# Key choice of an expert layer: 80 candidate pairs, fp16 one-hots and earlier gate exponentials

### What is the reference?

```python
def block(xb):
    q = (xb @ w_q).reshape(PEER_BLOCK, PEER_HEADS, 2, PEER_D_KEY // 2)
    s = jnp.einsum('thcd,cnd->thcn', q, sub_keys).astype(F32)
    s1, i1 = lax.top_k(s[:, :, 0], PEER_TOPK)
    s2, i2 = lax.top_k(s[:, :, 1], PEER_TOPK)
    cand_s = (s1[..., :, None] + s2[..., None, :]).reshape(PEER_BLOCK, PEER_HEADS, n_cand)
    cand_e = (i1[..., :, None] * PEER_N_KEYS + i2[..., None, :]).reshape(PEER_BLOCK, PEER_HEADS, n_cand)
    top_s, top_pos = lax.top_k(cand_s, PEER_TOPK)
    experts = jnp.take_along_axis(cand_e, top_pos, axis=-1)
    gate = jax.nn.softmax(top_s, axis=-1)
    act = jax.nn.gelu(jnp.einsum('thkd,td->thk', u_tab[experts], xb).astype(F32))
    return jnp.einsum('thk,thkd->td', (gate * act).astype(xb.dtype), v_tab[experts])
```

### Which lines change?

The sums of two sorted lists of 16 are cut to 80 pairs: the first row whole (16), rows 1 to 7 in their first eight columns (56), and the first column of rows 8 to 15 (8). The searches then run over 80 columns, and `places` turns a place in this layout back into row and column. The one-hots hold four places interleaved in fp16, are multiplied by an fp16 table of the keys, and are summed by adding halves (32, 16, 8, 4 columns of keys and places) instead of a reduction. The column counts given to `pace` are new, and `EXP_AT` goes from 28 to 21.

```diff
@@ -49,6 +49,7 @@
 EARLY = 12
 PH = 8
 TOPK = 16
+CAND = TOPK + 7 * 8 + 8
 SR = PH * NS
 TT = [(0, 128), (128, 128), (256, 8)]
 NEG = -1e30
@@ -79,7 +80,7 @@
 NGROUP = NSETS // GROUP_S
 LEAD_U = P - NGROUP * GROUP_U
 TURN_AT = 51
-EXP_AT = 28
+EXP_AT = 21
 
 
 def values_at(n):
@@ -369,10 +370,12 @@
         S2 = A(4 * P, 4, P)
         v16 = A(2 * 16 * TOPK, 2, 16, TOPK)
         i16u = A(2 * 16 * TOPK).bitcast(U32).rearrange("p (i g k) -> p i g k", i=2, g=16)
-        i16f = A(2 * 16 * TOPK, 2, 16, TOPK)
-        cand = A(2 * 256, 2, 256)
-        cand2 = A(2 * 256, 2, 256)
-        eqs = [A(PH * 256, PH, 256) for _ in range(2)]
+        cand = A(2 * CAND, 2, CAND)
+        cand2 = A(2 * CAND, 2, CAND)
+        eqs = [A(PH * 128).bitcast(F16).rearrange("p (g n) -> p g n", n=64) for _ in range(2)]
+        tabs = [A(PH * 32).bitcast(F16).rearrange("p (h n u) -> p h n u", h=PH, u=4) for _ in range(2)]
+        abh = A(2 * P).bitcast(F16).rearrange("p (i k n) -> p i k n", i=2, k=2)
+        top_low = A(P)
         ts16 = A(2 * PH * TOPK, 2, PH, TOPK)
         posu = A(2 * PH * TOPK).bitcast(U32).rearrange("p (i g k) -> p i g k", i=2, g=PH)
         abu = A(2 * 2 * P).bitcast(U32).rearrange("p (i two n) -> p i two n", i=2, two=2)
@@ -381,9 +384,6 @@
         smax = A(2 * PH, 2, PH, 1)
         qb = [A(NP_), A(NP_)]
 
-        key_of = lambda i, k: i16f[:, i].rearrange("p (h two) k -> p h two k", two=2)[:, :, k, :
-                                                   ].unsqueeze(2).broadcast_to([P, PH, TOPK, TOPK])
-        eq_rows = lambda e: e.rearrange("p h (a b) -> p h a b", a=TOPK)
 
         assert top[0] <= FIXED, (top[0], FIXED)
         top[0] = OH_AT
@@ -393,8 +393,9 @@
         v16s = A(2 * TOPK, 2, TOPK)[0:SR]
         i16su = A(2 * TOPK)[0:SR].bitcast(U32).rearrange("p (k n) -> p k n", k=2)
         i16sf = A(2 * TOPK, 2, TOPK)[0:SR]
-        cands = A(256)[0:SR]
-        cands2 = A(256)[0:SR]
+        cands = A(CAND)[0:SR]
+        cands2 = A(CAND)[0:SR]
+        lows = A(TOPK)[0:SR]
         eqss = [A(256, TOPK, TOPK)[0:SR] for _ in range(2)]
         ts16s = A(TOPK)[0:SR]
         posus = A(TOPK)[0:SR].bitcast(U32)
@@ -1708,72 +1709,103 @@
                 own(last)
                 pace(n)
 
+            def pair_sums(out, first, second, shape):
+
+                d = len(shape)
+                tt(out[..., 0:TOPK], first[..., 0:1].broadcast_to(shape + [TOPK]), second, ALU.add)
+                tt(out[..., TOPK:TOPK + 56].rearrange("p i (a b) -> p i a b" if d == 2 else "p (a b) -> p a b", b=8),
+                   first[..., 1:8].unsqueeze(d + 1).broadcast_to(shape + [7, 8]),
+                   second[..., 0:8].unsqueeze(d).broadcast_to(shape + [7, 8]), ALU.add)
+                return tt(out[..., TOPK + 56:CAND], first[..., 8:TOPK], second[..., 0:1].broadcast_to(shape + [8]), ALU.add)
+
             def choose_head(h, pace):
 
                 top16([(v16[:, i, 2 * h + k], i16u[:, i, 2 * h + k], S[:, i, 2 * h + k], S2[:, 2 * i + k])
                        for i in range(2) for k in range(2)], pace)
-                shape = [P, TOPK, TOPK]
-                for i in range(2):
-                    last = tt(cand[:, i].rearrange("p (a b) -> p a b", a=TOPK),
-                              v16[:, i, 2 * h].unsqueeze(2).broadcast_to(shape),
-                              v16[:, i, 2 * h + 1].unsqueeze(1).broadcast_to(shape), ALU.add)
-                own(last)
-                pace(2 * 400)
+                first, second = v16[:, :, 2 * h], v16[:, :, 2 * h + 1]
+                own(pair_sums(cand, first, second, [P, 2]))
+                pace(400)
                 top16([(ts16[:, i, h], posu[:, i, h], cand[:, i], cand2[:, i]) for i in range(2)], pace)
 
             def choose_samples(pace):
 
                 top16([(v16s[:, k], i16su[:, k], Ss[:, k], Ss2[:, k]) for k in range(2)], pace)
-                shape = [SR, TOPK, TOPK]
-                own(tt(cands.rearrange("p (a b) -> p a b", a=TOPK), v16s[:, 0].unsqueeze(2).broadcast_to(shape),
-                       v16s[:, 1].unsqueeze(1).broadcast_to(shape), ALU.add))
+                own(pair_sums(cands, v16s[:, 0], v16s[:, 1], [SR]))
                 pace(400)
                 top16([(ts16s, posus, cands, cands2)], pace)
 
+            def places(a, b, part):
+
+                own(v.scalar_tensor_tensor(part, a, 9.0, b, ALU.is_ge, ALU.mult))
+                own(tt(b, b, part, ALU.subtract))
+                own(v.scalar_tensor_tensor(part, a, -1.0, part, ALU.add, ALU.add))
+                v.tensor_scalar(a, a, 1.0, 8.0, ALU.is_equal, ALU.mult)
+                own(v.tensor_scalar(part, part, 0.0, None, ALU.max))
+                own(tt(b, b, a, ALU.add))
+                return v.tensor_copy(a, part)
+
             def gates(pace):
 
                 for i in range(2):
-                    v.tensor_copy(i16f[:, i], i16u[:, i])
                     best, pos = ts16[:, i], posu[:, i].rearrange("p h k -> p (h k)")
                     own(v.tensor_copy(smax[:, i], best[:, :, 0:1]))
                     tt(best, best, smax[:, i].broadcast_to([P, PH, TOPK]), ALU.subtract).then_inc(gate_in, 1)
-                    v.tensor_scalar(abu[:, i, 0, :], pos, 4, None, ALU.logical_shift_right)
-                    own(v.tensor_scalar(abu[:, i, 1, :], pos, 15, None, ALU.bitwise_and))
+                    v.tensor_scalar(abu[:, i, 0, :], pos, 3, None, ALU.logical_shift_right)
+                    own(v.tensor_scalar(abu[:, i, 1, :], pos, 7, None, ALU.bitwise_and))
                     own(v.tensor_copy(abf[:, i], abu[:, i]))
-                    pace(1200)
+                    own(places(abf[:, i, 0, :], abf[:, i, 1, :], top_low))
+                    v.tensor_copy(abh[:, i], abf[:, i])
+                    pace(1500)
                 v.tensor_copy(i16sf, i16su)
                 own(v.tensor_copy(smaxs, ts16s[:, 0:1]))
                 tt(ts16s, ts16s, smaxs.broadcast_to([SR, TOPK]), ALU.subtract).then_inc(gate_in, 1)
-                v.tensor_scalar(abus[:, 0], posus, 4, None, ALU.logical_shift_right)
-                own(v.tensor_scalar(abus[:, 1], posus, 15, None, ALU.bitwise_and))
+                v.tensor_scalar(abus[:, 0], posus, 3, None, ALU.logical_shift_right)
+                own(v.tensor_scalar(abus[:, 1], posus, 7, None, ALU.bitwise_and))
                 own(v.tensor_copy(abfs, abus))
-                pace(600)
+                own(places(abfs[:, 0], abfs[:, 1], lows))
+                pace(900)
+                few = keys8[:, 0:TOPK, :].rearrange("p n u -> p (n u)")
+
+                def table(i, k):
+                    return v.tensor_copy(tabs[k], i16u[:, i].rearrange("p (h two) n -> p h two n", two=2)[:, :, k, :
+                                                                      ].unsqueeze(3).broadcast_to([P, PH, TOPK, 4]))
 
                 def one_hot(i, k):
-                    return tt(eqs[k].rearrange("p h (a b) -> p (h a) b", a=TOPK),
-                              abf[:, i, k, :].unsqueeze(2).broadcast_to([P, P, TOPK]),
-                              C("iota")[:, 0:TOPK].unsqueeze(1).broadcast_to([P, P, TOPK]), ALU.is_equal)
+                    return tt(eqs[k].rearrange("p g (n u) -> p g n u", u=4),
+                              abh[:, i, k, :].rearrange("p (g u) -> p g u", u=4).unsqueeze(2).broadcast_to([P, 32, TOPK, 4]),
+                              few.rearrange("p (n u) -> p n u", u=4).unsqueeze(1).broadcast_to([P, 32, TOPK, 4]), ALU.is_equal)
 
                 def keys(i, k):
-                    return tt(eq_rows(eqs[k]), eq_rows(eqs[k]), key_of(i, k), ALU.mult)
-
-                def take(i, k):
-                    return v.tensor_reduce(sel[:, i, k, :], eqs[k].rearrange("p h (a b) -> p (h a) b", a=TOPK), AX.X,
-                                           ALU.add)
+                    rows = eqs[k].rearrange("p (h g) n -> p h g n", h=PH)
+                    return tt(rows, rows, tabs[k].rearrange("p h n u -> p h (n u)").unsqueeze(2).broadcast_to([P, PH, 4, 64]),
+                              ALU.mult)
+
+                def fold(k, n):
+                    return tt(eqs[k][:, :, 0:n], eqs[k][:, :, 0:n], eqs[k][:, :, n:2 * n], ALU.add)
+
+                def chosen(i, k):
+                    return tt(sel[:, i, k, :].rearrange("p (g u) -> p g u", u=4), eqs[k][:, :, 0:4], eqs[k][:, :, 4:8], ALU.add)
 
                 for i in range(2):
-                    one_hot(i, 0)
-                    pace(2190)
-                    own(one_hot(i, 1))
-                    pace(2190)
-                    keys(i, 0)
-                    pace(2190)
-                    own(keys(i, 1))
-                    pace(2190)
-                    take(i, 0)
-                    pace(2190)
-                    own(take(i, 1))
-                    pace(2190)
+                    for k in range(2):
+                        table(i, k)
+                        last = one_hot(i, k)
+                        if k == 0:
+                            pace(1600)
```

(14 more changed lines are left out.)

### What did one profiled run look like?

One profiled execution on the slowest core, in us unless ns is written; L12 is line 12 of the kernel. 1 busy time (PEld: TensorE's weight loads), 2 busy tenths in 40 slices (PEclk: granted clock), 3 DMA queues, 4 the chain that ended last, 5 costly groups with the idle time before them and its releaser, 6 DMA issues.

```text
span 2637.8 us, 54662 instructions
## 1 busy us (share of the span) xinstructions
PE 2579.1 (98%) x19336; PEld 2280.9 (86%) x19336; DVE 1788.1 (68%) x3581; ACT 1311.9 (50%) x2640; POOL 257.2 (10%) x359
## 2 busy tenths in 40 slices
PE   8988899999999999999999999999999999999998
PEld 6777689999998887877799999978999999888786
DVE  4735569968897555553677777738996889655554
ACT  1344224457776444443455555522446777544443
POOL 0035100000000100000013333310000000100000
PEclk9999999999999999999999999999999999999999
DMA  5321044554445656557013333323555444565653
GB/s 174 119 72 36 16 144 161 178 174 153 160 153 176 223 188 213 188 183 252 21 30 92 92 92 90 93 93 124 172 175 166 160 153 160 194 208 188 215 190 121
DMA packets 112868, 382.08 MB, mean 145 GB/s; under 512 B 17465, under 2 KB 21818, under 8 KB 112130
## 3 DMA queue, kind: packets, MB, share of 16 engines
q1 hardware_dynamic: 94706, 324.40, 37.1%
q0 software_dynamic: 17936, 54.67, 6.8%
HBM read 373.94 MB, written 5.06 MB: 144 GB/s over the span
## 4 chain that ended last, share of the span: by engine, by line
PE 91%; DVE 5%; issue 1%; ACT 1%; DMA 0%; DVEq 0%; POOL 0%; SPq 0%; ACTq 0%; POOLq 0%
PE ps L827 90%; DVE arena L1632 2%; DVE ring_lo L1632 1%; ACT arena L2430 1%; DVE arena L1636 1%; DVE arena L1761 1%; PE ps L1171 0%; PE ps L893 0%; PE ps L1176 0%; ACT L2430 0%; DVE arena L1647 0%; DMA cst<-in_consts 0%; DVE xbuf L1632 0%; ACT w_hi L2430 0%; DVE arena L1650 0%
## 5 line engine op out<-in xcount | busy, mean ns | idle before, releaser
L1632 DVE TENSOR_TENSOR ring_lo<-ring,w_hi 128x1024 fp32r<-128x1024 f32 x512 | 625.8, 1225 | 413.8 <-ACT w_hi L2430 409.0
L2430 ACT ACTIVATE arena<-ps 128x256 f32<-128x256 f32 (+24 forms) x995 | 411.1, 431 | 750.4 <-PE ps L827 689.0
L2430 ACT ACTIVATE w_hi<-ring 128x1024 fp32r<-128x1024 f32 x512 | 542.4, 1059 | 364.3 <-PE ps L827 353.8
L827 PE MATMUL ps<-x_hi,w_hi 128*128 128x264 f32 x2048 | 592.0, 289 | 2.9 <-DVE ring_lo L1632 2.9
L827 PE MATMUL ps<-x_hi,ring_lo 128*128 128x264 f32 x2048 | 581.7, 284 | 0.0
L827 PE MATMUL ps<-x_lo,w_hi 128*128 128x264 f32 x2048 | 581.7, 284 | 0.0
L827 PE MATMUL ps<-w_hi,h_lo 128*128 128x512 f32 x1024 | 406.5, 397 | 0.0
L827 PE MATMUL ps<-w_hi,h_hi 128*128 128x512 f32 x1024 | 403.8, 394 | 1.1 <-issue 1.1
L827 PE MATMUL ps<-ring_lo,h_hi 128*128 128x512 f32 x1024 | 401.0, 392 | 0.0
L827 PEld LDWEIGHTS ps<-x_hi,w_hi 128*128 128x128 f32 x2048 | 386.3, 189 | 4.3 <-issue 4.3
L827 PEld LDWEIGHTS ps<-x_lo,w_hi 128*128 128x128 f32 x2048 | 386.2, 189 | 0.0
(11 more groups left out here) (176 smaller groups left out, 2551.7 us busy)
## 6 DMA issues: line engine op xcount, KB each, us to landing
ring<-in_wstream SPq DMA_DIRECT2D x608, 512.0 KB, 3.3
arena<-in_cache_t POOLq DMA_DIRECT2D x128, 128.0 KB, 2.3
arena<-in_cache_n POOLq DMA_DIRECT2D x128, 128.0 KB, 2.3
arena<-in_mla_w POOLq DMA_DIRECT2D x1, 3072.0 KB, 10.3
arena<-in_state POOLq DMA_DIRECT2D x4, 512.0 KB, 4.0
out_wkv_s<-arena POOLq DMA_DIRECT2D x4, 512.0 KB, 4.6
arena<-in_cache_t SPq DMA_DIRECT2D x128, 16.0 KB, 1.8
arena<-in_consts SPq DMA_DIRECT2D x1, 1536.0 KB
```

What stands on the lines that cost most here:

```text
L827: return nc.tensor.matmul(out, lhsT, rhs, start=start, stop=stop, **kw)
L1632: return v.tensor_tensor(out, a, b, op)
L2430: return nc.scalar.activation(out, in_, func, **kw)
```

### How fast was the old version?

| | |
|---|---|
| time, median of 3 runs | 2642.7 us (2641.64 to 2644.8) |
| profiled execution, span | 2637.8 us |
| TensorE (PE) busy | 2579.1 us, 98% |
| weight loads (PEld) busy | 2280.9 us, 86% |
| VectorE (DVE) busy | 1788.1 us, 68% |
| ScalarE (ACT) busy | 1311.9 us, 50% |
| GpSimd (POOL) busy | 257.2 us, 10% |
| chain that ended last, by engine | PE 91%, DVE 5%, issue 1%, ACT 1% |
| its largest line | PE ps L827 90% |
| mean granted TensorE clock | 0.994 |

### What happened to the run time?

The edit cost 0.68% of the run time.

| | before | after |
|---|---|---|
| time, median of 4 runs each | 2643.75 us (2641.64 to 2647.28) | 2661.34 us (2657.9 to 2666.04) |
| ratio, 95% interval | | 1.0068 (1.0055 to 1.0081) |
| profiled execution, span | 2637.8 us | 2656.3 us |
| VectorE busy | 1788.1 us | 1744.8 us |
| TensorE busy | 2579.1 us | 2587.7 us |

The kernel is 17.6 us slower with 43 us less VectorE work. The prediction had the direction; the time lies above its range, which ended at 2656 us.

A forecast was written before the change was run, and what follows sets the result against it. TensorE was taken to bound the expert stage, waiting for VectorE's subtractions. VectorE's lag, 9.0 us against 5.3 before, was to add about 4 us per layer, 8 us in all: 2651 us, predicted as 2650.5, range 2642 to 2656.

The forecast's parts named there:

- the direction: Whole kernel: slower by over 0.2%, chance 0.65; within 0.2% 0.27, faster by over 0.2% 0.08.
- strongest other way: VectorE: dependent small steps and folds run nearer counted columns, 4 us less work per half, old stalls vanish: 2639 us.
- a search saves counted columns as well as time: Key choice: searches save pace counts and time, so heads 5 to 7 stay level with TensorE; work per subtraction inside `gates` matters.
- The work inside `gates`: VectorE in `gates`: 28.8 + 12 x 1.22 = 43.4 us for 12 tiles that TensorE eats in 34.4, 9.0 us behind.
- the part ahead of the one-hots: `places` in `gates`, per half plus samples: 7.7 us before the one-hots, counted as only 3,900 columns, 2.3 subtractions.
- each half of one-hots, products, folds and normalising: VectorE in `gates`: with tables, about 8.2 us per token half, counted as 7,080 columns, 4.2 subtractions.
- the samples' tail: End of VectorE's work in `gates`: an unchanged tail of 4.7 us.
- a subtraction: VectorE's lower-half subtraction, one per tile: 1.22 us, queued for every 1,680 columns counted by `pace`.
- A 2,048-column fp16 step: VectorE in `gates`: estimated at 1.15 us, from 0.5 us for a half-precision 512-column step.
- The lag grows by about 4 us per layer and passes through whole ...: 8 us in all: Expert stage: VectorE 9.0 us behind, before 5.3; all reaches TensorE, the lead of three tiles being already spent; 2651 us.
- The exponentials: ScalarE: moved earlier, they cost the same and hide behind VectorE's lag.
- The range: Whole kernel's time: 2642 to 2656 us around a predicted 2650.5 us.

### Why the prediction had the direction and missed the size

**The main cause.** The time rose because subtractions (`lower`) that TensorE waits for were queued too rarely among the new VectorE steps, not because VectorE had more to do. `pace` puts one into VectorE's queue for every 1,680 counted columns, and TensorE uses a tile in 2.87 us; with 1.14 us for the subtraction, 1.73 us are left for other work, so 1 us of it has to be counted as about 970 columns. The steps ahead of the one-hots take 3.3 us per token half, worth 3,200 columns, and were counted as 1,500. With the counts given to `pace` inside `gates` raised to match the trace and nothing else changed, the kernel took 2636.18 us, 0.9975 of the kernel before (0.996 to 0.9989), where the change as it was given takes 2661.34 us, 1.0068 of it (1.0055 to 1.0081). TensorE's waits in a layer went from 6.6 to 0.2 us. The prediction's "strongest other way", 2639 us, supposed that the new steps would run nearer their counts. They don't; but with counts nearer the steps the gain is there, so the condition was one of the program and not of the chip.

**The claim that a search saves counted columns as well as time, so that only `gates` matters,** held. TensorE lost no matmul from 420 to 460 us, where heads 5 to 7 are chosen. VectorE idles more instead: from 418 to 560 us it waits 32.5 us for upper halves against 13.8 us, as it can be no more than three tiles ahead; most of that lies behind `gates`, which now ends at about 512 us in place of 538. So 43 us less VectorE work by itself bought nothing.

**The work inside `gates`** was a little undersized. From its first step at 467.70 us to the end of the `lower` behind the samples' part, at about 512.3 us, VectorE takes 44.6 us and makes 12 subtractions, forecast 43.4 us and 12. By term: the part ahead of the one-hots 8.7 us (forecast 7.7), each half of one-hots, products, folds and normalising 9.4 us (8.2), the samples' tail 3.4 us (4.7, of which 0.9 is a normalising that I had counted twice), a subtraction 1.14 us from start to start (1.22). A 2,048-column fp16 step took 1.218 us by the trace, estimated 1.15. The Trainium skill ("VectorE: DVE Perf Modes", the perf-mode tier table) gives 1224 ns for a tensor_tensor of that size in bf16; the trace, with fp16, agrees. VectorE is thus 10.2 us behind 12 tiles of TensorE, not 9.0.

**"The lag grows by about 4 us per layer and passes through whole ...: 8 us in all"** is the step that failed; the lag is how far VectorE falls behind TensorE's tiles inside `gates`. The stretch from tile 0 to TensorE's first matmul after the chosen keys are taken behind tile 51 grew by 7.8 us per layer (152.9 to 160.7), nearly twice the forecast. The lag itself grew by 5.0 us: 10.2 us now, against 5.2 before (56.9 us for 18 tiles that TensorE uses in 51.7). It did pass through whole, as 5.2 us more of waits (6.6 less 1.4). But a wait costs more than it lasts, and this second term was put at nothing: the last wait lasts 3.7 us, and behind it TensorE runs at 1.2 GHz for 3.3 us, with 0.22 us from matmul to matmul in place of 0.12, which costs about 1.6 us. That it follows from the long wait is shown as far as runs go: with one more subtraction queued ahead of the samples' one-hots the longest wait was 1.4 us, the clock stayed at 1.00, and 3.2 us per layer came back, of which only 2.0 were waits. A wait at full clock has a smaller surcharge: around one of 1.27 us two matmuls start 1.55 us apart and the next 0.20 us later, in place of 0.12 us each, so 0.24 us are lost besides the wait. With five waits in place of three that is an estimated 0.5 us. The last 0.5 us of the 7.8 isn't resolved.

**The rest.** The profiled executions differ by 18.5 us (the medians by 17.6), and the two layers' stretches give 15.6 of it. Another 2.8 us come in the second layer's attention stage, where the trace shows a granted clock of 0.76 from 1280 to 1300 us against 0.91 before. That clock lies between 0.74 and 0.91 over the eight kernels measured here, and no run ties it to the change; it is left open.

**The exponentials** were put down as no cost, and none showed: at tile 24 in place of 21 the kernel took 2659.55 us, 1.0067 of the kernel before against 1.0068. But I saw only what they cost ScalarE, not why they had to move. With the candidate cut alone and the exponentials left at tile 28 VectorE stood 4.2 us ahead of the first half's normalising, and the kernel took 2654.2 us; with the exponentials at tile 21 it took 2649.1 us, and the stretch shrank by 4.9 us in the first layer and 5.7 us in the second. With fewer counted columns ahead of it VectorE comes to that wait after fewer subtractions. By the counts the whole change would reach it after the subtractions for tiles 0 to 25, while ScalarE at `EXP_AT` = 28 would want tile 27 used first, so it could not end at all; that was argued from the counts and not tried.

**The range.** It assumed that a lag costs what it lasts. With a clock that falls after a long wait the upper end should have had 2 x 1.6 us more, and more again for the undersized work. That the direction came out right is no luck: VectorE was behind in `gates` as forecast, and TensorE waited for nothing but its subtractions.

### What carries over to other kernels?

Where one engine's queue interleaves a bottleneck's supply with other work by an estimated count, the estimate is part of the schedule: after making that work faster or splitting it into small steps, read the time between two supplies from the trace and set the counts by it. Count small dependent steps by their start-to-start time, about 0.33 us for 128 f32 columns here, and not by their columns. Budget a wait of the bottleneck at more than it lasts. And look for waits that another engine ends at a fixed tile: they have to move when the work in front of them shrinks.

### What did the runs show of the hardware?

In the expert stage TensorE's granted clock fell to 0.50 after idle stretches of 3.0, 3.7 and 4.6 us and stayed at 1.00 after 1.4 us, and the half clock lasted some 3 us. The Trainium skill ("TensorE: Matmul & The Clock Gate", HAM oscillation) describes such a fall after a wait, so that the next work starts at half rate; the trace agrees, with 0.22 us from matmul to matmul at 0.50 and 0.12 us at 1.00. The first matmul behind a wait need not be at half rate, though. With the fp16 one-hots and sums alone, the first layer's wait of 3.03 us is followed by eight matmuls 0.12 to 0.20 us apart, and the half rate begins about 1 us after the restart. With the candidate cut alone and the exponentials at tile 28 it begins at once, behind 4.58 us:

```profile
522.22 0.36 PE L827 MATMUL ps<-x_hi,w_hi 128*128 128x264 f32 x1 [3.03 <-DVE ring_lo L1632]
522.42 0.29 PE L827 MATMUL ps<-x_lo,w_hi 128*128 128x264 f32 x1
...
523.53 0.42 PE L827 MATMUL ps<-x_hi,w_hi 128*128 128x264 f32 x1
```

```profile
508.49 0.56 PE L831 MATMUL ps<-x_hi,w_hi 128*128 128x264 f32 x1 [4.58 <-DVE ring_lo L1636]
508.85 0.42 PE L831 MATMUL ps<-x_lo,w_hi 128*128 128x264 f32 x1
```

A dependent f32 step of 128 columns with two tensors as inputs took 0.29 us, with 0.33 us from one start to the next, and one of 16 columns still 0.17 us and 0.20 us. The changed kernel's VectorE, inside `places` for a token half and for the samples:

```profile
468.83 0.29 DVE L1739 SCALAR_TENSOR_TENSOR arena<-arena 128x128 f32<-128x128 f32 x1
469.16 0.29 DVE L1633 TENSOR_TENSOR arena<-arena 128x128 f32<-128x128 f32 x1
469.48 0.29 DVE L1741 SCALAR_TENSOR_TENSOR arena<-arena 128x128 f32<-128x128 f32 x1
...
477.40 0.17 DVE L1739 SCALAR_TENSOR_TENSOR arena<-arena 64x16 f32<-64x16 f32 x1
477.60 0.17 DVE L1633 TENSOR_TENSOR arena<-arena 64x16 f32<-64x16 f32 x1
477.80 0.17 DVE L1741 SCALAR_TENSOR_TENSOR arena<-arena 64x16 f32<-64x16 f32 x1
```
